# Two-stage prologue of a hybrid decoder layer: the unread bf16 products between its narrow stretches are taken out

### What does this kernel compute?

```python
ada = (c @ w_ada + b_ada).reshape(B, 6, D)             # shift, scale, gate for the mixer, then for the FFN
h = rms_norm(x, g_pre_mix) * (1.0 + scale_m) + shift_m
proj = h @ w_in                                        # queries, keys, values, forget logits, gates
...
```

### What was edited?

All calls of `keep_busy` go, with the function and its banks: 24, 2, 2 and 4 products in stage one, 2 and 5 in stage two, 39 in all. Every other instruction, its order and its waits stay.

```diff
             bias_columns(0)
-            keep_busy(24, BUSY_BANK[0])
             ada_direct(0)
             ada_columns(0)
             pe.wait_ge(xn_ok, 2)
             for g in range(4):
                 transpose_group(g, xin[:, 0:4])
-            keep_busy(2, BUSY_BANK[0])
             for g in range(4, KD):
                 transpose_group(g, xin[:, 0:4])
             ada_direct(1)
-            keep_busy(2, BUSY_BANK[0])
             ada_columns(1)
             pe.wait_ge(xt_kept, KD)
             bias_columns(1)
-            keep_busy(4, BUSY_BANK[0])
...
             ada_direct(2)
             ada_columns(2)
             ada_direct(3)
-            keep_busy(2, BUSY_BANK[1])
             ada_columns(3)
-            keep_busy(5, BUSY_BANK[1])
             first_tiles(4, True)
```

More of the change, by code:

```diff
@@ L312, in hybrid_layer @@
     COL_BANK = (4, 2)
-    BUSY_BANK = (6, 3)
     KQ = KD // 2
@@ L2105, in ada_direct @@
                         nc.tensor.matmul(column(j, oc), wada[:, j, k, oc * P:(oc + 1) * P], pcols[:, k:k + 1], start=False, stop=False)
-            def keep_busy(n, bank):
-                for _ in range(n):
-                    nc.tensor.matmul(PS[:, bank], identb[:, :], maskb[:, :, :].rearrange("p a n -> p (a n)"), start=True, stop=True)
             def ada_columns(nth):
```

### What does the profiler show before the change?

The page is one execution under the profiler, slowest core; times in us unless marked ns, Lnnn a source line. Parts: engine busy times, 40 slices in busy tenths (PEclk is TensorE's granted clock), DMA queues, the critical chain, the costliest instruction groups (busy, mean ns, idle before and its releaser), DMA issues.

```text
span 1421.5 us, 19953 instructions
## 1 busy us (share of the span) xinstructions
PE 1402.5 (99%) x6983; PEld 1155.9 (81%) x6993; DVE 981.5 (69%) x1405; ACT 561.8 (40%) x1137; POOL 574.2 (40%) x463
## 2 busy tenths in 40 slices
PE   7999999999999999999999999999999999999998
PEld 5998787777778888888888888888888888888886
DVE  4776897656555666765745897667667766697767
ACT  6621487555552000101343543333333333454443
POOL 1225755234263544333301257767677774000000
PEclk9999999999999999999999999999999999999999
DMA  9501031111223645342332254444434446976773
GB/s 342 164 16 31 9 90 53 53 60 38 112 74 101 159 125 159 116 114 95 111 142 75 74 159 129 128 147 148 132 127 120 130 125 222 320 232 194 248 235 119
DMA packets 174811, 185.69 MB, mean 131 GB/s; under 512 B 15904, under 2 KB 128648, under 8 KB 174096
## 3 DMA queue, kind: packets, MB, share of 16 engines
q1 hardware_dynamic: 168480, 179.40, 40.2%
q10 hardware_dynamic: 6256, 5.31, 1.1%
HBM read 148.98 MB, written 35.69 MB: 130 GB/s over the span
## 4 chain that ended last, share of the span: by engine, by line
PE 94%; DVE 3%; ACT 2%; issue 1%; DMA 0%; ACTq 0%; DVEq 0%
PE PS L2067 70%; PE PS L2230 10%; PE PS L2284 2%; PE PS L2311 2%; PE PS L2338 2%; PE PS L2339 2%; PE PS L2088 1%; PE PS L2109 1%; PE PS L2267 1%; PE PS L2303 1%; DVE rope_b L1534 1%; PE PS L2406 0%; PE PS L2288 0%; ACT p_a L1090 0%; ACT s_row L1101 0%
## 5 line engine op out<-in xcount | busy, mean ns | idle before, releaser
L939 POOL TENSOR_TENSOR ws_lo<-s_tmp,ws_hi 128x512 fp32r<-128x512 f32 x76 | 117.6, 1548 | 84.0 <-ACT ws_hi L1276 84.0
L1622 DVE TENSOR_TENSOR pt_lo<-PS,pt_hi 128x512 fp32r<-128x512 f32 (+3 forms) x128 | 74.2, 580 | 74.1 <-ACT pt_hi L1112 73.6
L2067 PE MATMUL PS<-T_hi,ws_hi 128*128 128x512 f32 x320 | 124.5, 389 | 0.0
L2067 PE MATMUL PS<-T_lo,ws_hi 128*128 128x512 f32 x320 | 124.5, 389 | 0.0
L2067 PE MATMUL PS<-T_hi,ws_lo 128*128 128x512 f32 x320 | 124.5, 389 | 0.0
L2067 PE MATMUL PS<-db_hi,da_hi 128*128 128x512 f32 x308 | 119.8, 389 | 0.0
L2067 PE MATMUL PS<-db_lo,da_hi 128*128 128x512 f32 x308 | 119.8, 389 | 0.0
L2067 PE MATMUL PS<-db_hi,da_lo 128*128 128x512 f32 x308 | 119.8, 389 | 0.0
L848 POOL CAST w_hi<-wraw 128x1024 fp32r<-128x1024 f32 x39 | 44.2, 1134 | 173.9 <-PE PS L2067 113.3
L2067 PE MATMUL PS<-act_hi,w_hi 128*128 128x512 f32 x288 | 113.3, 393 | 0.0
L2067 PE MATMUL PS<-act_hi,w_lo 128*128 128x512 f32 x288 | 112.1, 389 | 0.0
(11 more groups left out here) (331 smaller groups left out, 3716.4 us busy)
## 6 DMA issues: line engine op xcount, KB each, us to landing
dn_raw<-ff_dram SPq DMA_DIRECT2D x66, 256.0 KB, 4.3
adaraw<-in_w_ada_dram SPq DMA_DIRECT2D x32, 512.0 KB, 4.0
wraw<-in_w_in_dram SPq DMA_DIRECT2D x25, 512.0 KB
wraw<-in_w_ffn_in_dram SPq DMA_DIRECT2D x24, 512.0 KB, 5.1
ff_dram<-sl SPq DMA_DIRECT2D x22, 512.0 KB, 6.1
w2t<-in_w_ffn_out_dram SPq DMA_DIRECT2D x22, 512.0 KB, 6.8
w2sum_dram<-w2s SPq DMA_DIRECT2D x11, 1024.0 KB, 5.8
dn_raw<-w2sum_dram SPq DMA_DIRECT2D x44, 256.0 KB, 4.5
```

What stands on the lines that cost most here:

```text
L939: pool.tensor_tensor(ws_hl[i][1][:, :, :], left(par, i), ws_hl[i][0][:, :, :].bitcast(F32), ALU.subtract)\
L1622: nc.vector.tensor_tensor(pt_hl[gp % 3][1][:, 0:n], PS[:, 4 + gp % 2, 0:n], pt_hl[gp % 3][0][:, 0:n].bitcast(F32), ALU.subtract).then_inc( ...
L2067: ins = nc.tensor.matmul(out_ap, lhs[a], rhs[b], start=first and i == 0, stop=last and i == 2)
```

### What were the times without the change?

| what | value |
|---|---|
| median of three runs | 1423.16 us (1422.91 to 1424.52) |
| profiled execution | 1423.25 us, span 1421.5 us |
| PE busy | 1402.5 us, 99% of the span |
| PE in the chain that ended last | 94% |
| granted clock of PE, 20 to 22, 22 to 24, 24 to 26 us | 0.68, 0.50, 0.97 |
| the same, 26 to 44 us | 1.00 |
| the same, 44 to 46, 46 to 50, 50 to 52, 52 to 70 us | 0.65, 0.50, 0.64, 1.00 |
| first value products of stage one, of stage two start | 29.45 us, 47.41 us |

### Did it help?

Change in run time: +0.36%.

Without the 39 unread products the kernel takes 1427.79 us, median of seven runs (1425.71 to 1430.37); the kernel before took 1423.16 us in seven runs (1421.74 to 1424.52). The ratio is 1.0036, with a 95% interval of 1.0027 to 1.0046: slower by 4.6 us in the medians. The scatter of single executions has grown from 2.8 to 4.7 us. The profiled execution after took 1430.34 us (span 1428.6 us) and lies at the upper end, so its trace shows more loss than the median has.

The account below looks back on a forecast made before the run. TensorE sets the order, fed by two short chains through column sums, VectorE and ScalarE. Terms +1.0 +1.6 -0.8 +0.2 = +2.0 us, with no later TensorE idle time to absorb it: 1425.2 us, range 1422.2 to 1428.6.

Parts of the forecast that it names:

- The rival that any work keeps the clock up: First 24 replaced by one-column products: any work keeping TensorE from idling raises the clock; 1423 to 1425 us, no chance given.
- the unread products are mostly off the path: Both stages: unread products partly fill TensorE's waiting time; removing them takes only some 0.8 us off the path, in stage two.
- the narrow products would run at half clock and make the transposes late: Stage one: without early products, narrow column products run at half clock, transposes up to 1 us later; counted +1.0 us.
- a half-clock price of transposes and value products: 16 transposes 3.04 us against 1.75 at full clock; a value product 0.27 us against 0.15.
- The loss of 1.6 us by value products at half clock: Stage one: value products, before at full clock from 29.45 us, run at half clock for some 3.4 us; +1.6 us.
- -0.8 us for products off the path: Stage two: taking out the five products and the two before the column sums takes some 0.8 us off the path.
- +0.2 us for the clock: Stage two: the clock falls as before and returns somewhat later, 0 to 1 us of loss; counted +0.2 us.
- The other way that was named: Transposes alone raise the clock until the value products; only stage two's 0.8 us counts: 1422.4 us; no chance of its own.

### Why was the prediction right in direction and range, and short in size?

The main cause: without the unread products TensorE does the first narrow products of the prologue and the transposes behind them at half clock (1.2 GHz), which takes 5.28 us instead of 2.57 us for the first 24 records alone, and in many executions it does part of its first value products at half clock too. These are two separate parts; the third part of the change cost nothing that the runs show.

- **The first 24 products, 3.1 us.** With these alone taken out, the kernel took 1426.02 us against 1422.88 us (ratio 1.0024, 1.0015 to 1.0033), in every execution alike. They end at 16.87 us, when the weights that TensorE needs next have just landed (16.5 us in the trace after the change), so taking them out frees no time; but they leave the clock up. After them the 24 records of one-column products took 2.57 us, without them 5.28 us; the eight records of the sums behind took 0.89 and 1.71 us. The transposes, and all that hangs on them, then start some 3 us late. That this is the clock is read from the durations, since the profiler had not yet recorded it there; where it had, at 0.50 in stage two, eight such records of sums took 1.72 us. The Trainium skill, page "TensorE: Matmul & The Clock Gate", Part 1, says that half rate is the default state and that activity releases it. The trace agrees on the first: the products after 7.17 us of idle time ran at half clock. On the second, 7 us of one-column products in the place of the first 24 left it at half clock here, as told below.
- **The eight short insertions of stage one, about 2 us on average, and uneven.** With these alone taken out the kernel took 1425.21 us against 1422.46 us, ratio 1.0013 (1.0004 to 1.0022), but from 1421.23 to 1428.03 us, and the later the lower the mean granted clock, from 0.997 down to 0.991. In the profiled one of these the value products started on time, at 29.26 us, and went at 0.27 us each instead of 0.15 up to about 35 us. The Trainium skill, page "TensorE: Matmul & The Clock Gate", Part 1, says that the point at which half rate gives way to full varies from run to run; what varied here is whether the clock fell ahead of the value products.
- **The seven of stage two, no loss that the runs show.** Without them the kernel took 1422.69 us against 1422.88 us (ratio 1.0003, 0.9994 to 1.0012). In the profiled execution the value products start 0.86 us earlier, and some 0.2 us of it go again because more of them run at half clock.

By the ratios the three parts taken out alone cost 0.24 + 0.13 + 0.03 = 0.40%, and all together 0.36% (0.27 to 0.46): they add up within the intervals.

The rival that any work keeps the clock up fell. With all 39 out and one-column products for 7 us in the place of the first 24, the records behind them still took 5.28 us, and the kernel 1427.15 us (ratio 1.0036), as with nothing in their place.

Step by step, the prediction of +2.0 us, 1425.2 us in all, against 1427.79 us. The time lies in the upper part of the range (1422.2 to 1428.6 us), and the outcome, slower by over 0.2%, was given 0.40, less than the 0.56 for a change within 0.2%.

- That the unread products are mostly off the path, since they fill waits for weights and for the first act_hi piece (the high part of h, without which the value products can't start), was right.
- That the narrow products would run at half clock and make the transposes late was right, but the term was mis-sized: up to 1 us was said, and the first value product started 3.55 us later in the profiled execution, 3.7 us later with the first 24 alone taken out. The prediction knew a half-clock price of transposes and value products, but had none for `ada_direct`, the one-column products that add rows of the conditioning weights, whose 24 records cost 2.7 us more. Its price for 16 transposes, 3.04 us, was itself too low for the half clock: it came from a stretch at 0.68 and 0.50, while 16 took 3.52 us with the first 24 alone taken out, at half clock throughout. This term is most of the shortfall.
- The loss of 1.6 us by value products at half clock was of the right kind: 2.48 us in the profiled execution, 2.2 us where only the short insertions were missing. But the way to it was another. The prediction tied it to the missing early products, as a clock not yet back. In the profiled execution the clock was back by 29.4 us, when eight narrow records took 0.95 us, fell again just before 32 us in 1.49 us of idling, and came back at about 38.8 us, 5.8 us after the value products had begun, where 3.4 us were forecast. The runs show this loss with the 24 in place and the short insertions gone, and not with the 24 gone and the short ones in place.
- Stage two was put at -0.8 us for products off the path and +0.2 us for the clock. With its seven alone taken out both came out, at -0.86 and +0.22 us in the profiled execution; with all 39 out its two stretches were +0.38 and +0.60 us, since there its narrow products ran longer at half clock (the eight records of its last sums 1.72 us instead of 1.23 us) and the full clock came back later.
- The other way that was named, in which the transposes alone bring the clock up and it stays up to the value products, is real: it is what the fastest executions with only the first 24 put back did (1422.20 us). But the 24 are needed for the time that it forecast, 1422.4 us.

What stays open: why one execution of the same kernel loses the clock ahead of the value products and another doesn't, and which of the two pairs around the transposes counts. The length of the idle stretch alone does not tell: with 1.54 us of it, in an execution with only the 24 put back, the clock stayed up, and with 1.20 us, without the four ahead of the value products, it fell.

### What carries over to other kernels?

Work whose result nobody reads can still pay when it runs in time in which TensorE would wait, and when what follows it is on the path; price the work that follows at both clocks, the narrowest products first, since their time doubled too (2.57 and 5.28 us here), and check that a price for the half clock was taken where the clock was low throughout. Ask of each insertion by itself whether it does something: here 24 products were worth 3.1 us, eight some 2 us, and seven nothing that the runs show. When an edit touches the clock, look at the scatter of single runs beside their mean granted clock, since one trace shows only one of several ways in which it can go.

### What did the runs show of the hardware that was not expected?

- After 7 us of one-column products on end, with TensorE shown as busy throughout, the next 24 records took 5.28 us, as after idle time.
- Without the four products ahead of the value products the clock fell in the midst of full work, 1.6 us after the value products had begun, with an idle stretch of 1.20 us before them. In another run it stayed up after an idle stretch of 1.54 us at the same place.
- The granted clock in the stretches reads 1.00 from the start of the program up to the first recorded change, even where durations are those of half clock (in the kernel after, 24 one-column records in 5.28 us from 16.56 us on and 24 transposes in 5.20 us from 23.54 us on).
